# The second block's attention one step deeper, and its gates in matmuls of 512 and 256 columns

**Profiler page.** One profiled execution on the slowest core, in us unless ns is written; L12 is line 12 of the kernel. 1 busy time (PEld: TensorE's weight loads), 2 busy tenths in 40 slices (PEclk: granted clock), 3 DMA queues, 4 the chain that ended last, 5 costly groups with the idle time before them and its releaser, 6 DMA issues.

```text
span 1508.5 us, 23679 instructions
## 1 busy us (share of the span) xinstructions
PE 1486.8 (99%) x9345; PEld 1307.4 (87%) x9345; DVE 1059.3 (70%) x1375; ACT 810.5 (54%) x1072; POOL 33.2 (2%) x58
## 2 busy tenths in 40 slices
PE   8999999999999999999999999999999999999998
PEld 8988988888888889998988888888889988888886
DVE  7999766667656576976766567666576966856566
ACT  7887553434444455766544445544456675554443
POOL 2011000000000001000000000000001000000000
PEclk9999999999999999999999999999999999999999
DMA  9423555557455676534645666365775525546652
GB/s 258 140 84 113 173 177 195 195 181 245 160 198 191 195 231 172 154 113 119 217 139 195 194 221 222 114 221 175 240 223 144 168 80 161 180 151 199 205 172 108
DMA packets 207020, 264.92 MB, mean 176 GB/s; under 512 B 14186, under 2 KB 176356, under 8 KB 206948
## 3 DMA queue, kind: packets, MB, share of 16 engines
q1 hardware_dynamic: 206884, 263.91, 54.8%
q10 hardware_dynamic: 64, 0.02, 0.0%
HBM read 262.86 MB, written 1.05 MB: 175 GB/s over the span
## 4 chain that ended last, share of the span: by engine, by line
PE 87%; DVE 3%; ACT 1%; issue 0%; DVEq 0%; ACTq 0%
PE bank L467 46%; PE bank L521 23%; PE bank L525 12%; PE bank L2124 2%; PE bank L2138 1%; PE bank L2153 1%; DVE wl L434 1%; PE bank L882 1%; PE bank L2128 0%; ACT wh L427 0%; PE bank L2155 0%; PE bank L2161 0%; DVE u_parts L956 0%; PE bank L2229 0%; PE bank L2275 0%
## 5 line engine op out<-in xcount | busy, mean ns | idle before, releaser
L434 DVE TENSOR_TENSOR wl<-raw,wh 128x2048 fp32r<-128x2048 f32 (+4 forms) x238 | 516.7, 2186 | 173.1 <-ACT wh L427 171.7
L427 ACT CAST wh<-raw 128x2048 fp32r<-128x2048 f32 (+4 forms) x238 | 428.5, 1814 | 108.0 <-PE bank L467 105.5
L521 PE MATMUL bank<-u_parts,wh 128*128 128x512 f32 x1520 | 380.0, 392 | 0.1
L521 PEld LDWEIGHTS bank<-u_parts,wh 128*128 128x128 f32 x1520 | 276.4, 189 | 52.4 <-issue 0.8
L467 PE MATMUL bank<-u_parts,wh 128*128 128x256 f32 (+1 forms) x1280 | 238.5, 287 | 0.5 <-DVE wl L434 0.4
L525 PEld LDWEIGHTS bank<-u_parts,wl 128*128 128x128 f32 x1520 | 207.4, 190 | 14.8
L525 PE MATMUL bank<-u_parts,wl 128*128 128x256 f32 x1520 | 211.9, 282 | 0.0
L467 PEld LDWEIGHTS bank<-u_parts,wh 128*128 128x128 f32 (+1 forms) x1280 | 197.8, 190 | 2.9 <-issue 1.6
L467 PE MATMUL bank<-u_parts,wl 128*128 128x256 f32 (+1 forms) x640 | 180.6, 282 | 0.0
L467 PE MATMUL bank<-wh,hh 128*128 128x512 f32 x440 | 172.2, 391 | 0.5
L467 PE MATMUL bank<-wl,hh 128*128 128x512 f32 x440 | 171.8, 390 | 0.0
(11 more groups left out here) (385 smaller groups left out, 1784.3 us busy)
## 6 DMA issues: line engine op xcount, KB each, us to landing
raw<-ffn_wg SPq DMA_DIRECT2D x44, 1024.0 KB, 5.3
raw<-ffn_wu SPq DMA_DIRECT2D x44, 1024.0 KB, 5.3
raw<-ffn_wd SPq DMA_DIRECT2D x44, 1024.0 KB, 5.0
raw<-w_ff SPq DMA_DIRECT2D x32, 1024.0 KB, 5.2
raw<-w_in SPq DMA_DIRECT2D x28, 1024.0 KB, 5.5
raw<-w_out SPq DMA_DIRECT2D x12, 1024.0 KB, 5.0
raw<-w_gate SPq DMA_DIRECT2D x8, 1024.0 KB, 5.6
raw<-w_in SPq DMA_DIRECT2D x16, 512.0 KB, 7.3
```

Of the source, the lines that this page charges most:

```text
L427: ins = act.copy(dst, src)
L434: ins = dve.tensor_tensor(dst, src, upper.bitcast(F32), ALU.subtract)
L521: return pe.matmul(two(bank[b + f]), slab_view(wh, slot, KD, WCOLS)[:, k, f * P:(f + 1) * P], u_parts[:, k, :, :], start=k == 0, stop=Fals ...
```

**Old kernel.**

| | us |
|---|---|
| median of 3 runs | 1510.05 (1510.04 to 1510.14) |
| profiled execution | 1510.26, span 1508.5 |
| PE busy | 1486.8 (99%) |
| PEld busy (weight loads, beside PE) | 1307.4 (87%) |
| DVE busy | 1059.3 (70%) |
| ACT busy | 810.5 (54%) |

**Reference program.**

```python
def token_mixer(x, w_in, ...):
    c_q, c_kv, k_pe, q_n, kv_n, g_n, gate_m, gate_n = jnp.split(x @ w_in, offsets, axis=-1)
    ...
    o_m = mla_attention(q_nope, q_pe, k_nope, k_pe, v_m).reshape(B, T, MLA_HEADS * MLA_V)
    ...
    o_n = nsa_attention(qn, k_c, kvs[:, :, 1], k_s, kvs[:, :, 3], k_w, kvs[:, :, 5], gates, ...)
    y = jax.nn.sigmoid(gate_m) * (o_m @ w_proj_mla) + jax.nn.sigmoid(gate_n) * (o_n @ w_proj_nsa)
    return y @ w_out

def second_block(x, ...):
    for l in range(DEPTH_2):                                    # 2 layers
        x = layer_norm(ALPHA * x + 0.5 * swiglu(x, ffn1_wg[l], ...), ...)
        x = layer_norm(ALPHA * x + token_mixer(x, w_in[l], ...), ...)
        x = layer_norm(ALPHA * x + 0.5 * swiglu(x, ffn2_wg[l], ...), ...)
    return x
```

**Change tried.** The gates are computed tile by tile (`pe_gate`): per k one matmul of the upper weights with both parts of u, 512 columns, and one of the lower weights with the upper part, 256 columns. The two halves of the bank are then added: ScalarE copies the one to `gates`, VectorE adds the other, ScalarE takes the tanh. In the attention the transposes run two steps and the values three steps behind the scores, with a third pair of buffers for the probabilities, and a step is now values, scores, transposes, one whole gate tile. At the opening of the input projection the second slab's first token tile is computed around the second half's transposes (`opening_tokens`). In the first block's feed-forward the last slab is split by quarters, two of them after the last hidden tile, and the down projection takes it quarter by quarter.

```diff
+        def pe_gate(pe, l, t):
+            n, f = where[("gate2", l)] + t // 2, t % 2
+            slot, b = pe_slab(pe, n), bank[4 + f]
+            if t < 2:
+                pe.wait_ge(lin2[f], 4 * l + 4)
+            else:
+                pe.wait_ge(gate_added, GT * l + t - 1)
+            for k in range(KD):
+                pe.matmul(two(b), slab_view(wh, slot, KD, WCOLS)[:, k, f * P:(f + 1) * P], u_parts[:, k, :, :],
+                          start=k == 0, stop=False, skip_group_check=True)
+                mm = pe.matmul(b[:, 0:T], slab_view(wl, slot, KD, WCOLS)[:, k, f * P:(f + 1) * P], uh[:, k, :],
+                               start=False, stop=k == KD - 1, skip_group_check=True)
+            mm.then_inc(used[slot] if f == 1 else gate_tiled, 1)
...
+        def opening_tokens(pe, n, j):
...
+            pe_slab(pe, n)
+            part(0, 0, range(KD))
+            pe_slab(pe, n + 1)
+            turn_half(pe, j, 1, lambda: part(1, 0, range(3)))
+            part(1, 0, range(3, KD))
+            for i in range(2):
+                part(i, 1, range(KD)).then_inc(used[slabs[n + i][2]], 1)
...
-            for s in range(NP + 2):
+            for s in range(NP):
                 if s == HEADS // 2:
                     pe.wait_ge(rope_done, NROPE * l + NROPE)
-                if s < NP:
-                    pe_scores(pe, l, s)
-                if s < NS:
...
-                    lin_quarter(pe, n, 4 + i % 2, j)
...
-                if 1 <= s <= NP:
-                    pe_turn(pe, l, s - 1)
-                if s < NS:
-                    lin_quarter(pe, n, 4 + i % 2, j + 1)
+                if s >= 3:
+                    pe_values(pe, l, s - 3)
+                pe_scores(pe, l, s)
+                if s >= 2:
+                    pe_turn(pe, l, s - 2)
+                pe_gate(pe, l, 2 * EARLY + s)
...
-                if s >= 2:
-                    pe_values(pe, l, s - 2)
-            pe_up_first(pe, where[("proj", l)], 1)
+            pe_values(pe, l, NP - 3)
+            pe_turn(pe, l, NP - 2)
+            pe.wait_ge(ct_taken, l + 1)
+            zero_bank(pe, 7)
+            pe.wait_ge(o2_taken, 8 * l + 4)
+            pe.wait_ge(exp_done, NU * (l + 1))
+            pe_up_first(pe, where[("proj", l)], 0)
+            pe_values(pe, l, NP - 2)
+            pe_turn(pe, l, NP - 1)
+            pe_up_first(pe, where[("proj", l)], 1, (0,))
+            pe_values(pe, l, NP - 1)
+            pe_up_first(pe, where[("proj", l)], 1, (1,))
...
+        def act_gate_copy(act, l, t):
...
+            act.copy(gates[:, t, :], bank[4 + t % 2][:, T:2 * T]).then_inc(gate_copied, 1)
...
-            for s in range(NP + 2):
+            for s in range(NP + 3):
+                if s >= 3 and group_ends(s - 3):
+                    act.wait_ge(o_done, NU * l + 2 * (s - 2))
+                    act.copy(bh[:, out_group(s - 3), :], bank[6][:, 0:T]).then_inc(o2_half, 1)
                 if s < NP:
                     for e in range(2):
                         act_exp(act, l, s, e)
+                if 2 <= s <= NP + 1:
+                    for e in range(2):
+                        act_turned(act, l, s - 2, e)
+                if 1 <= s <= NS:
+                    act_gate_copy(act, l, 2 * EARLY - 1 + s)
                 if s < NS:
                     act_round_half(act, where[("gate2", l)] + EARLY + s // 2 + 2, s % 2)
...
+                if s != 1 and s <= NS + 1:
+                    act_gate_tanh(act, l, 2 * EARLY - 1 if s == 0 else 2 * EARLY - 2 + s)
...
+        def dve_gate_add(dve, l, t):
+            dve.wait_ge(gate_copied, GT * l + t + 1)
+            dve.tensor_tensor(gates[:, t, :], gates[:, t, :], bank[4 + t % 2][:, 0:T], ALU.add).then_inc(gate_added, 1)
...
@@ (VectorE, last hidden tile of the first block's feed-forward)
-                            between()
+                            for q in range(2):
+                                dve_split_quarter(dve, LAST_SLAB[j], q, down_part)
...
                     ins.then_inc(hid_ready, 1)
+                    dve_split_quarter(dve, LAST_SLAB[j], 2, down_part)
+                    dve_split_quarter(dve, LAST_SLAB[j], 3)
```

More of the change, by code:

```diff
@@ L289, in hybrid_ssm_attention_kernel @@
         turned = sem("turned")
+        down_part = sem("down_part")
         first_half, y_first = sem("first_half"), sem("y_first")
@@ L445, in act_round_half, with dve_split_quarter @@
                 ins.then_inc(rounded[slot], 1)
-        def dve_split_quarter(dve, n, j):
+        def dve_split_quarter(dve, n, j, part=None):
             _w, _p, slot, u = slabs[n]
@@ L453, in dve_split_quarter @@
             ins = dve.tensor_tensor(wl[:, slot, c], raw[:, slot, c], wh[:, slot, c].bitcast(F32), ALU.subtract)
-            if j == 3:
+            if part is not None:
+                ins.then_inc(part, 1)
+            elif j == 3:
                 ins.then_inc(split[slot], 1)
@@ L486, in rows_part, with rows_tile @@
             return mm
+        def rows_tile(pe, slot, b0, xh, xl, k, tt, half):
+            t = slice(tt * P, (tt + 1) * P)
+            return mm3(pe, two(bank[b0 + 2 * tt + half]), xh[:, k, t], xl[:, k, t],
+                       feats(slab_view(wh, slot, 2, D)[:, k, :], half), feats(slab_view(wl, slot, 2, D)[:, k, :], half), False, False)
         def rows_pe(pe, slot, b0, xh, xl, k0, j):
@@ L500, in rows_two @@
                 rows_part(pe, slot_a, b0, *a, 0, half)
-            slot_b, *b = wait_b()
-            for half in range(2):
-                rows_part(pe, slot_b, b0, *b, 0, half).then_inc(tok_half, 1)
+            if j == 2:
+                slot_b, b = slabs[LAST_SLAB[j]][2], (lasth, lastl, 0)
+                for k in range(2):
+                    if k == 1:
+                        wait_b()
+                    for half in range(2):
+                        if k + half < 2:
+                            pe.wait_ge(down_part, 2 * k + half + 1)
+                        else:
+                            pe_slab(pe, LAST_SLAB[j])
+                        mm = rows_tile(pe, slot_b, b0, lasth, lastl, k, 0, half)
+                        if k == 1:
+                            mm.then_inc(tok_half, 1)
+            else:
+                slot_b, *b = wait_b()
+                for half in range(2):
+                    rows_part(pe, slot_b, b0, *b, 0, half).then_inc(tok_half, 1)
             for half in range(2):
@@ L874, in parts_count, with turn_half @@
             return KD + out_count(j, tt, half)
-        def turn_half(pe, j, tt):
+        def turn_half(pe, j, tt, between=None):
             y = y_tok if j == 1 else res_tok
             for half in range(2):
+                if half == 1 and between is not None:
+                    between()
                 pe.wait_ge(tok_out, out_count(j, tt, half))
@@ L1127, in first_tokens, with part @@
             mm.then_inc(used[slot], 1)
+        def opening_tokens(pe, n, j):
+            def part(i, tt, ks):
+                slot, c = slabs[n + i][2], slice(tt * P, (tt + 1) * P)
+                w, v = slab_view(wh, slot, KD, WCOLS), slab_view(wl, slot, KD, WCOLS)
+                for k in ks:
+                    if k % 4 == 0 and i == 0:
+                        pe.wait_ge(norm_out, parts_count(j, tt, k // 4))
+                    mm = mm3(pe, bank[5 - i][:, tt * WCOLS:(tt + 1) * WCOLS], uh[:, k, c], ul[:, k, c], w[:, k, :], v[:, k, :],
+                             k == 0, k == KD - 1)
+                return mm
+            pe_slab(pe, n)
[5 more added lines that the diff above has]
+                part(i, 1, range(KD)).then_inc(used[slabs[n + i][2]], 1)
         def pair_tokens(pe, n, b, j):
@@ L1148, in pair_tokens @@
                             mm.then_inc(used[s], 1)
[L1150 to L1160, removed]
+        GT = 2 * KD
+        def pe_gate(pe, l, t):
[3 more added lines that the diff above has]
+                pe.wait_ge(lin2[f], 4 * l + 4)
+            else:
+                pe.wait_ge(gate_added, GT * l + t - 1)
[5 more added lines that the diff above has]
+            mm.then_inc(used[slot] if f == 1 else gate_tiled, 1)
         def lin_tokens(pe, n, b, c0, width, c, kt=KD, at=0, xa=uh, xb=ul):
@@ L1705, in b1_pe, with pe_up_first @@
             ffn_pe(pe, N_FFN1, SLABS1, False, 0, 2)
-        def pe_up_first(pe, n, half):
+        def pe_up_first(pe, n, half, tiles=(0, 1)):
             slot = pe_slab(pe, n)
-            for f in (2 * half, 2 * half + 1):
+            for f in [2 * half + i for i in tiles]:
                 for k in range(KS):
@@ L1716, in pe_up_first @@
                              bh[:, k, :], bl[:, k, :], f % 2 + k == 0, k == KS - 1)
-            if half == 1:
+            if half == 1 and tiles[-1] == 1:
                 mm.then_inc(used[slot], 1)
@@ L2031, in hybrid_ssm_attention_kernel @@
         late = raw[:, LEAD, :]
-        probs = [flat(hid)[:, 0:ATT], flat(act_out)[:, 0:ATT], late[:, 0:ATT], late[:, ATT:2 * ATT]]
```

(90 more changed lines are left out.)

**Estimate beforehand.** The prediction took TensorE, busy for 99% of the span, to bound the kernel. Its terms, 3.7 + 1.6 + 1.5 - 0.7 = 6.1 us less, gave 1504.0 us, between 1501.8 and 1507.9.

**After the run.** New time over old: 1.0086, so slower.

The changed kernel takes 1523.2 us (1522.99 to 1523.51) against 1510.1: a ratio of 1.0086, 95% interval 1.0073 to 1.0098. It is slower by 13 us, where 6 us faster was forecast.

The account below looks back on a forecast made before the run.

Parts of the forecast that it names:

- The margin it did name: Attention step: copies of the transposed probabilities ready at 3.4 us, TensorE asking after about 3.45 us; fits by 0.05 us.
- The two parts outside the attention: Projection openings: filler matmuls remove waits, 1.6 us less; first feed-forward's last weights, split in quarters: 1.5 us less.
- The new gates: Gate tiles, 32 in all: 512- and 256-column matmuls take 2.79 us instead of 2.91 per tile, 3.7 us less.
- the early adds: Start of the attention, VectorE crowded by four early adds: 0.3 to 0.4 us lost per layer, 0.7 in all.
- The prediction's rival: Attention steps: ScalarE hands probabilities over 0.4 us late in 24 steps, 9.6 us lost, 1513.5 us; chance of slower 0.07.
- the 0.115 us per tile: Gate tiles: saving claimed for each of 32 tiles from the new form of matmuls, 3.7 us in all.

**Why the prediction was wrong.**

The change came out at 1523.2 us, 13 us slower than the kernel before, and 1504.0 was forecast.

**The main cause.** In every second step of the attention VectorE waits for a signal that stands for more than it needs: both rounded halves of a weight slab, where it is about to split the first. The change moved ScalarE's half rounding behind the copies of the transposes and the gate's copy, so that this wait grew from 2.2 to 3.2 us, and it put work behind the wait that TensorE needs within the next step: the gate's add. Over both layers TensorE waited 13.3 us for adds and 2.6 us for copies, where it had waited for nothing in the attention before. With VectorE waiting for the half that it needs, and nothing else changed, the changed kernel took 1503.55 us: some 19 us hung on this wait.

**The step that failed.** The prediction timed one step of the attention and found that ScalarE's copies of the transposes would just fit, by 0.05 us. It named the copy, add and tanh that each gate tile brings, but its timing took ScalarE's list as exponentials and copies, and VectorE's as the maximum alone. It left out that the half rounding is on that list, that the diff moves it, and that VectorE works in order and stops at its first split until it is done. The margin it did name nearly held: in the changed kernel the values waited at most 0.3 us for their copies, and with VectorE's wait cut not at all. VectorE's adds were priced only at the crowded start of the attention, at 0.7 us, and at nothing in the steps, where TensorE waited 13.3 us for them. The Trainium skill (TensorE: Matmul & The Clock Gate, section "Architectural detail: the array is 16× 32×32, not 1× 128×128") calls the queues of ScalarE and VectorE strict FIFO. The traces agree: VectorE stood idle for 3.22 us in front of a split, with the scaling and the add behind it.

**Why that wait gave no warning.** It was there in the kernel before, 26.3 us over both layers, while TensorE waited for nothing in the attention; taking it away there left the time at 1510.7 us. What it costs depends on what stands behind it. With the new gates in the old order and the old wait of 2.2 us the time was 1516.1 us, and 1505.4 with the wait cut.

**The parts together.** The late rounding alone, in the kernel before, cost 3 us (1513.9 against 1510.6). The deeper order alone neither gained nor cost: with the old gates and the wait cut the attention took 125.44 us per layer, as against 125.47 before. With the new gates and the wait cut it took 124.19 us, and 124.73 in the old order. With the rounding back in its old place the changed kernel took 1524.9 us, because then the copies were late. Nor is the add the only way from VectorE to TensorE: with the old gates and no add, in the deep order with the wait uncut, the time was 1520.5 us, by way of late maxima, exponentials and copies.

**What was right, and by how much.** The two parts outside the attention were put at 3.1 us together; alone they took 1506.8 us against 1510.0 beside it, 3.2 less, or 3.7 by distances within the traces. The new gates were put at 3.7 us less 0.7 for the early adds, 3.0 in all; where nothing waits, they save 1.25 us per layer, 2.5 in all. So the forecast of 1504.0 us is near what the change gives once its one wait is cut, 1503.6 and 1504.3 us in two timings. In part that is luck: the gates gave half a microsecond less than was put and the parts outside about as much more. The prediction's rival, a hand-over that is late in each step, for 1513.5 us, was of the right kind, but it named the wrong wait, priced it too low, and was given too small a chance.

**What to carry to other kernels.**

When a diff reorders a helper engine's list, go through one step's whole list on every engine and ask of each wait what it stands for: one that costs nothing today sets the price of whatever is put behind it. Where work is done in parts over several steps, signal each part; here one more signal turned 1523.2 us into 1503.6, which beats the kernel before. Price an edit of several parts between marks that no part touches: here 4 us of gain lay under 16 us of loss.

**What the runs showed of the hardware.**

A gate tile takes longer between the attention's other work than in a run of such tiles, in the old form as in the new. In the feed-forward the eight matmuls of 512 columns and the eight of 256 took 1.84 + 0.95 = 2.79 us. In the changed kernel's attention, with VectorE's wait cut and the eight of 512 put ahead of the eight of 256, as in the feed-forward, the timeline has:

```profile
674.22 0.82 PE L2195 MATMUL bank<-ident,raw 128*128 128x128 f32 x6
674.80 2.07 PE L1210 MATMUL bank<-u_parts,wh 128*128 128x512 f32 x8
676.71 1.11 PE L1213 MATMUL bank<-u_parts,wl 128*128 128x256 f32 x8
677.75 0.43 PE L2210 MATMUL bank<-stat,shared 128*64 128x256 f32 x1
```

From start to start the eight of 512, behind the transposes, took 676.71 - 674.80 = 1.91 us, and the eight of 256, ahead of the values, 677.75 - 676.71 = 1.04, together 2.95. A tile of the old form, in the same deeper order with the wait cut, begins at 664.59 in its trace, and the values behind it at 667.63: 3.04 us for 24 matmuls of 256 columns, against 5.81 / 2 = 2.905 in a run of 48 of them. So the two changes between kinds of work cost 0.13 us around a tile of the old form and 0.16 around one of the new, and of the 0.115 us per tile that the prediction counted on some 0.09 are left in this step. What these hundredths are made of was not tried.

The program's start varies too: a long run of 186 matmuls ahead of everything that was edited began between 171.9 and 174.3 us in the profiles of these kernels. Differences of about a microsecond are therefore better read from distances within a trace than from medians.
